# Recurrent branch of a two-block fp32 kernel: gate products in four PSUM banks instead of two, convolution accumulated in SBUF instead of PSUM

### Which function is being tuned?

```python
xb, g = jnp.split(h @ w_in, 2, axis=-1)                    # 1024 -> 2 x 1536
xp = jnp.pad(xb, ((0, 0), (3, 0), (0, 0)))
xc = conv_b + conv_w[3] * xp[:, 3:3 + S]
for k in range(3):
    xc = xc + conv_w[k] * xp[:, k:k + S]
xh = xc.reshape(B, S, 12, 128)
r = sigmoid(einsum('bshi,hij->bshj', xh, gate_a_w) + gate_a_b)
i = sigmoid(einsum('bshi,hij->bshj', xh, gate_x_w) + gate_x_b)
log_a = -8 * r * softplus(-lam)
a = exp(log_a)
bterm = sqrt(-expm1(2 * log_a)) * (i * xc)
hseq = scan(h_t = a_t * h_{t-1} + bterm_t)
y = (hseq * silu(g)) @ w_out
```

### What does the change do?

The gate products of odd rounds go to banks 6 and 7 and those of even rounds stay in 4 and 5, so that TensorE waits for the gate activations of two rounds before instead of one. ScalarE's first convolution term and the two intermediate tap sums go to the SBUF tile `b_xc`, in place, instead of bank 6 or 7.

```diff
-                if not first(r):
-                    pe.wait_ge(*due("b_thi", r))
+                if not (isinstance(r, int) and r < 2):
+                    pe.wait_ge(*due("b_thi", r - 1))
                 for g in range(2):
-                    nc.tensor.matmul(PS[4 + g], B_ST[:, parity, g, :], B_XC[:, parity, :], start=True, stop=True).then_inc(S("b_gates"), 1)
+                    nc.tensor.matmul(PS[4 + 2 * parity + g], B_ST[:, parity, g, :], B_XC[:, parity, :], start=True, stop=True).then_inc(S("b_gates"), 1)
...
-                nc.scalar.activation(TR_, PS[4], ACT.Tanh, scale=0.5, bias=HBA[:, bass.ds(r, 1)]).then_inc(S("b_thr"), 1)
+                nc.scalar.activation(TR_, PS[4 + 2 * parity], ACT.Tanh, scale=0.5, bias=HBA[:, bass.ds(r, 1)]).then_inc(S("b_thr"), 1)
                 wait(act, *due("b_gates", 2 * r + 2))
-                nc.scalar.activation(TI_, PS[5], ACT.Tanh, scale=0.5, bias=HBX[:, bass.ds(r, 1)]).then_inc(S("b_thi"), 1)
+                nc.scalar.activation(TI_, PS[5 + 2 * parity], ACT.Tanh, scale=0.5, bias=HBX[:, bass.ds(r, 1)]).then_inc(S("b_thi"), 1)
...
-                nc.scalar.activation(PS[6 + parity], B_XB[:, parity, XB0:XB0 + SEQ], ACT.Identity,
+                nc.scalar.activation(B_XC[:, parity, :], B_XB[:, parity, XB0:XB0 + SEQ], ACT.Identity,
                                      scale=V_[:, bass.ds(VEC["conv"] + 3 * KB + r, 1)], bias=V_[:, bass.ds(VEC["conv_b"] + r, 1)]).then_inc(S("b_xc0"), 1)
...
                     tapped = nc.vector.scalar_tensor_tensor(
-                        out=B_XC[:, parity, :] if tap == 2 else PS[6 + parity], in0=B_XB[:, parity, XB0 - 3 + tap:XB0 - 3 + tap + SEQ],
-                        scalar=V_[:, bass.ds(VEC["conv"] + tap * KB + r, 1)], in1=PS[6 + parity], op0=ALU.mult, op1=ALU.add)
+                        out=B_XC[:, parity, :], in0=B_XB[:, parity, XB0 - 3 + tap:XB0 - 3 + tap + SEQ],
+                        scalar=V_[:, bass.ds(VEC["conv"] + tap * KB + r, 1)], in1=B_XC[:, parity, :], op0=ALU.mult, op1=ALU.add)
```

### Where does the old version spend its time?

How to read it: one execution, slowest core, us unless ns; L and a number is a source line. 1 busy time by engine, 2 the same in 40 slices (tenths; PEclk the granted TensorE clock), 3 DMA queues, 4 the chain that set the end, 5 groups by cost and what they waited for, 6 DMA issues and landing times.

```text
span 2118.0 us, 25791 instructions
## 1 busy us (share of the span) xinstructions
PE 1946.8 (92%) x8740; PEld 1548.2 (73%) x8740; DVE 982.3 (46%) x1476; ACT 441.8 (21%) x790; POOL 1353.2 (64%) x1305
## 2 busy tenths in 40 slices
PE   6999999999898999999688999897978959999995
PEld 5778888777687888888566656596756748888884
DVE  5156662388745222341754773744473263222113
ACT  2011111176521111110211333122112221111000
POOL 5666667667586777766865762433863557777764
PEclk9999999999999999999988998898999979999997
DMA  4222233322132222221221110001311112223221
GB/s 162 82 87 90 88 110 120 109 80 79 60 105 94 99 99 99 102 110 67 90 80 60 60 60 20 1 1 40 111 68 60 60 40 80 99 99 106 109 82 40
DMA packets 24545, 169.82 MB, mean 80 GB/s; under 512 B 2720, under 2 KB 2848, under 8 KB 6432
## 3 DMA queue, kind: packets, MB, share of 16 engines
q1 hardware_dynamic: 22896, 159.92, 21.3%
q10 hardware_dynamic: 1584, 9.05, 1.2%
HBM read 166.86 MB, written 2.10 MB: 80 GB/s over the span
## 4 chain that ended last, share of the span: by engine, by line
PE 80%; DVE 14%; ACT 3%; issue 3%; DMA 0%; POOL 0%; DVEq 0%; ACTq 0%; POOLq 0%
PE bank L335 20%; PE bank L337 20%; PE bank L336 20%; PE bank L371 2%; DVE temps L981 2%; PE bank L373 2%; PE bank L372 2%; DVE residual L982 1%; DVE temps L444 1%; DVE scratch_cols L402 1%; PE bank L1399 1%; PE bank L1251 1%; PE bank L1721 1%; PE bank L1716 1%; PE bank L1253 1%
## 5 line engine op out<-in xcount | busy, mean ns | idle before, releaser
L288 POOL TENSOR_TENSOR weights_lo<-raw_weights,weights_hi 128x512 fp32r<-128x512 f32 (+3 forms) x592 | 820.2, 1385 | 49.4
L286 POOL TENSOR_SCALAR weights_hi<-raw_weights 128x512 fp32r<-128x512 f32 (+3 forms) x592 | 414.5, 700 | 529.6 <-PE bank L337 406.8
L335 PE MATMUL bank<-x_hi,weights_hi 128*128 128x512 f32 x1344 | 537.2, 400 | 12.0 <-DVE fox_q L1353 10.4
L336 PE MATMUL bank<-x_hi,weights_lo 128*128 128x512 f32 x1344 | 526.0, 391 | 0.0
L337 PE MATMUL bank<-x_lo,weights_hi 128*128 128x512 f32 x1344 | 526.0, 391 | 0.0
L335 PEld LDWEIGHTS bank<-x_hi,weights_hi 128*128 128x128 f32 x1344 | 254.8, 190 | 70.7 <-DVE fox_q L1353 10.8
L336 PEld LDWEIGHTS bank<-x_hi,weights_lo 128*128 128x128 f32 x1344 | 254.4, 189 | 57.4 <-issue 5.4
L337 PEld LDWEIGHTS bank<-x_lo,weights_hi 128*128 128x128 f32 x1344 | 254.0, 189 | 53.3
L335 PE MATMUL bank<-ffn_y_hi,weights_hi 128*128 128x512 f32 x352 | 137.5, 391 | 1.6 <-DVE temps L922 1.6
L337 PE MATMUL bank<-ffn_y_lo,weights_hi 128*128 128x512 f32 x352 | 137.0, 389 | 0.0
L336 PE MATMUL bank<-ffn_y_hi,weights_lo 128*128 128x512 f32 x352 | 137.0, 389 | 0.0
(11 more groups left out here) (362 smaller groups left out, 3025.4 us busy)
## 6 DMA issues: line engine op xcount, KB each, us to landing
raw_weights<-in_ffn_up SPq DMA_DIRECT2D x44, 1024.0 KB, 4.8
raw_weights<-in_ffn_down SPq DMA_DIRECT2D x16, 1408.0 KB, 5.8
raw_weights<-in_a_ug SPq DMA_DIRECT2D x16, 1024.0 KB, 4.7
raw_weights<-in_b_in SPq DMA_DIRECT2D x12, 1024.0 KB, 4.7
raw_weights<-in_a_out SPq DMA_DIRECT2D x8, 1024.0 KB, 4.8
raw_weights<-in_a_v SPq DMA_DIRECT2D x7, 1024.0 KB, 4.8
raw_weights<-in_b_out SPq DMA_DIRECT2D x8, 768.0 KB, 4.3
raw_weights<-in_gdn_qkv SPq DMA_DIRECT2D x6, 1024.0 KB, 4.8
```

The source lines that it names most:

```text
L286: nc.gpsimd.tensor_scalar(hi, raw, 1.0, 0.0, ALU.mult, ALU.add).then_inc(S("units_hi"), 1)
L288: nc.gpsimd.tensor_tensor(lo, raw, hi.bitcast(F32), ALU.subtract).then_inc(units_ready, 1)
L335: nc.tensor.matmul(ps, wh, xh[:, k, :], start=k == 0, stop=False)
L336: nc.tensor.matmul(ps, wl, xh[:, k, :], start=False, stop=False)
```

### How long did it take before?

| | |
|---|---|
| median of three runs | 2119.79 us (2118.92 to 2119.85) |
| profiled execution: time, span | 2119.79 us, 2118.0 us |
| TensorE matmul busy | 1946.8 us, 92% |
| VectorE busy | 982.3 us, 46% |
| ScalarE busy | 441.8 us, 21% |
| GpSimd busy | 1353.2 us, 64% |
| chain that ended last, by engine | PE 80%, DVE 14%, ACT 3%, issue 3% |

### Did it help?

New time over old: 1.0051, so slower.

The changed kernel takes 2130.17 us (median of six runs, 2128.22 to 2132.62) against 2119.38 us before: ratio 1.0051, 95% interval 1.0038 to 1.0063. It is 10.8 us slower; the forecast was 2120.4 us and no change.

A forecast was written before the change was run, and what follows sets the result against it. TensorE was taken to bound the steady rounds, busy for all 12.65 us. Banks 0, taps in the rounds 0 and the tail +0.6 us gave 2120.4 us, between 2118.4 and 2123.5.

The forecast's parts named there:

- the second pair of gate banks: Steady rounds: TensorE shows no idle time waiting for the gate banks, so a second pair is worth 0 us.
- the mechanism: Convolution taps on VectorE: working from SBUF to SBUF, they lose time to GpSimd's weight splits beside them.
- 0.9 us for the three taps: Each round: the three taps overlap one unit's split and together take 0.9 us more, not a full stretch each.
- the claim that it fits: Steady rounds: 0.9 us fits into VectorE's 1.04 us wait for TensorE, so rounds stay at 12.65 us.
- the round of slack in the banks: Steady rounds: a small excess of VectorE would be held by the banks, which have a round of slack.
- its +0.6 us: Tail of 28.40 us: the taps stand ahead of L801 and overlap about one shorter unit's split, about +0.6 us.
- The strongest alternative named: Ten rounds: every tap stretches to 1.77 us, VectorE's round 14.26 us, kernel about 2136 us; slower by over 0.2%: 0.11.

### Why was the prediction wrong?

**The cause.** The kernel is 10.8 us slower because the three convolution taps now read both their inputs from SBUF, beside GpSimd's splits of the weights, and with that VectorE's round is 13.84 us where TensorE's is 12.65. TensorE waits for the convolution, 10.0 us in seven waits. With only a quarter of the splits done in this phase, the rest left out, the changed kernel and the kernel before take 2113.58 and 2113.30 us and a tap from SBUF takes 0.75 us again: without the contention there is no loss.

**Right: the second pair of gate banks is worth nothing.** The prediction argued so from TensorE having no idle time in a round. With the convolution alone moved, and the gate products in two banks as before, the kernel took 2130.28 us against 2130.17 with the whole change. Beside a convolution in PSUM the second pair could not be tried, as the sums hold its banks.

**Right: the mechanism.** The prediction expected the taps to lose time to GpSimd, as other operations did. A tap that takes its sum from PSUM took 0.75 us although GpSimd's subtraction ran beside it for 1.30; a tap with both inputs in SBUF took 1.78 us and the subtraction 1.61. With a quarter of the splits the same tap took 0.75. The Trainium skill, "SBUF — State Buffer", section "Who interferes with whom", states that a VectorE instruction with two SBUF inputs contends with a GpSimd instruction that reads SBUF, and that one with at most one SBUF input, outside the 2-port modes, does not. The trace agrees, with 1.78 us against 0.75 for a tap of the same size.

**Wrong: the size, 0.9 us for the three taps, and with it the claim that it fits.** The prediction assumed that they overlap one unit's split and put nothing on the operations around them, and held that sum against the 1.04 us that VectorE waited for TensorE in a round (in the last eight of the twelve rounds). The taps' stretch grew from 2.55 to 4.49 us, so 1.9 us. Two things were left out:

- GpSimd is slowed as well, which the prediction had read on another operation and left out of this sum. The split beside the taps went from 2.01 to 2.75 us a unit, GpSimd's busy time in a round from 9.00 to 10.16, and the taps now lie beside parts of three units, not one.
- The taps had been the stretch of the round in which a split ran beside VectorE without hindering either. Once they contend too, the order shifts against GpSimd: the scan falls under a split and takes 2.20 us instead of 1.23, while the operation at L801, which fell beside one before (1.77 us), now runs where GpSimd waits (0.68 us). Some of it is given back. VectorE's round without its wait for TensorE was 12.64 - 1.04 = 11.60 us before and is 13.84 after, so 2.24 us more, over twice the 1.04 us that it had to spare: 1.83 us of it is busy time (11.20 to 13.03), and 0.41 us is a wait for ScalarE that VectorE's wait for TensorE had covered.

**Of no help: the round of slack in the banks.** The prediction expected a small excess to be held by it. With two taps moved, VectorE's round of 12.68 us did leave TensorE's at 12.65; the excess of the three was not small. 13.84 - 12.65 = 1.19 us is added in each steady round and nothing takes it out again; in the profiled executions the last round's first operation on VectorE came 11.36 us later. The slack hid that from TensorE only for a while: its first wait for the convolution ends at 484.98 us, with VectorE some 6 us late, and at the end of the phase the work left is VectorE's own, so the lag counts in full. About 1.2 us of the 11.36 were there before the taps could add up: in the first round, behind a wait of 2.9 us, TensorE stayed at 1.2 GHz (granted clock 0.50) up to 422.4 us, where in the kernel before it rose at 419.6, so the first gate products came at 425.68 us instead of 424.45. With the convolution alone moved it rose late as well, some 6 us after TensorE's wait ahead of the phase, as here, against 3.1 before; whether that belongs to the change is not shown.

**The tail was not where the time went.** The prediction put its +0.6 us there. The three taps of the last round did cost about what it put there, 0.73 us more (2.56 to 3.29 us). But from the last round's first operation on VectorE to the first residual addition of the output projection it is 28.44 us after and 29.66 before, 1.2 us shorter: the operations behind the taps meet fewer splits (the scan behind them 1.41 us before, 1.23 after), and 0.7 us of the difference is TensorE's, whose three matmuls there run at 2.4 GHz (granted clock 1.00) where they ran at 1.2 before (0.50). Then 1.4 us are lost. Behind waits of 1.54 and 1.73 us TensorE's matmuls start 0.43 us apart until 592.89 us, at the 1.2 GHz level (granted clock 0.50), and 0.23 us apart behind that, at 2.4. After the second of these waits, for the split weights, this lasted 5.7 us, where it was 2.7 us before. 11.36 - 1.2 + 1.4 makes 11.5 us at the last residual addition, and the span is 11.2 us longer.

**The strongest alternative named was nearer, in part by luck.** It said that every tap stretches to 1.77 us, giving a round of 14.26 us and 2136 us. One tap took 1.78 us and the other two 2.56 together; the round was 13.84 us. It put 3.06 us on the taps, which grew by 1.9; it left out the scan, which grew by 1.0, and what other operations gave back; and it started from VectorE's busy time of 11.20 us, not from the 11.60 us that its round took. These largely cancel. The way to a slower end was right, and it was given too small a chance.

**It acts as a threshold, not as a price per tap.** With the last tap alone moved the kernel took 2118.69 us, no change, but that tap happened to run mostly after the split and VectorE's work in a round grew by only 0.06 us; where an operation lies against the splits matters as much as its operands. With the last two taps moved that work grew by 1.1 us, from 11.60 to 12.68, and used up the wait. TensorE's rounds stayed at 12.65 us, and the kernel took 2122.59 us, 3.3 us more (1.3 to 5.5): in its trace the loss lies behind the rounds, in a wait of 1.2 us of the last gate products for the convolution and in 5.7 us of TensorE at 1.2 GHz (granted clock 0.50) after its wait for the split weights, where it was 2.7 us before. The third tap brings the rest, with 1.19 us in each steady round. How much of the 2.24 us of a round is the taps' own and how much the shifted operations' was not separated by a run; the traces show 1.9 us on the taps and 1.0 us on the scan, with gains elsewhere.

### What carries over to other kernels?

Before an operation on VectorE is moved from PSUM to SBUF, look at what GpSimd does beside it: with both inputs in SBUF the 0.75 us tap became 1.78 us here. Count the loss for the whole round of the engine, with the slower partner and the operations that are pushed under it, and set it against the spare time in a round; 1.04 us of wait in a 12.65 us round was just used up by two taps and passed by three. Here an excess of 1.19 us over TensorE's round added up round by round, whatever the banks held.

### What was not expected of the hardware?

- Both sides of the contention are lengthened in the traces: VectorE's tap from 0.75 to 1.78 us and GpSimd's subtraction beside it from 1.30 to 1.61.
- The scan is hit as well: 1.23 us alone, 2.20 us beside a split.
- ScalarE's write of the first convolution term took 0.80 us into SBUF and 0.78 us into PSUM, so nothing was gained there.
